# Thirteen weight slots and four high buffers in an eight-core decoder kernel that had twelve and five

## The chip, the cores and the metric

The kernel is one launch on the 8 cores of one Trainium2 chip. The time is that of the slowest core, in device microseconds (us). Every core works on 128 rows of tokens with all of the weights, and in float32: a matrix product is made exact enough by splitting each operand into a rounded part, here called high, and the difference from it, called low.

## The reference

Two consecutive layers of a decoder, run for a prompt of 512 positions and for eight samples of four new tokens that share the weights (width 1024):

```python
for i in range(DEPTH):                        # DEPTH = 2
    a = _rms(h, prm['norm_mix'][i])
    y = conv_mla_mixer(a) if i % 2 == 0 else chunk_gmlp_mixer(a)
    h = h + y
    h = h + _sqrelu_mlp(_rms(h, prm['norm_ffn'][i]), prm['w_ff1'][i], prm['w_ff2'][i])
    gate = jax.nn.sigmoid(_rms(h, prm['norm_ple'][i]) @ prm['w_ple_gate'][i])
    h = h + gate * (p[i] @ prm['w_ple'][i])
return _rms(h, prm['norm_f'])
...
def _sqrelu_mlp(a, w1, w2):                   # 1024 -> 4096 -> 1024
    hid = jnp.maximum(a @ w1, 0)
    return (hid * hid) @ w2
```

The mixer of layer 0 is a gated short convolution beside attention with 8 heads over a latent cache (rank 256): the keys and values of a head come out of the latent rows through `w_uk` and `w_uv`, the samples attend to 2048 cached positions each. The mixer of layer 1 is a gated product over chunks of 128 positions: `s = ws @ v` with `ws` the lower triangle of a 128 x 128 matrix for each of 8 groups (the "spatial weights"), then `(u * s) @ w_out`.

## The kernel before, in words

**The weight stream.** Projection weights from the output projection of layer 0 onwards come as 90 units of 128 x 2048 floats, 1 MB each (88 of them go through the splitting below). SP, the queue that issues transfers, loads them in order into SLOTS = 12 places (`slots`, lines 89 to 121 and 190). `FIRST` names, for each slot, the tile whose completion frees the place for its first unit, since the slots lie under data of the attention part; `order` in `plan_slots` says which slot takes the first unit, which the second, and so on; later a unit goes where the unit twelve before it was, once that is used up.

For each unit ScalarE (ACT) makes the rounded copy, high, in one of HIGHS = 5 buffers (`highs`, line 192; the copy itself is line 1122 in `split_highs`), VectorE (DVE) writes the difference, low, over the unit in its slot (line 1461 in `split_lows`), and TensorE (PE) makes twelve matmuls of 512 columns from it (lines 918 to 920: high by x_high, low by x_high, high by x_low, for four rows). Which buffer a unit gets is `high_of` (line 428). Apart from the first ones a copy waits for the unit that used its buffer before, five back (line 1104); the first ones wait for the last reader of the data that lies under them.

**The order of the work.** Each engine has one program, an order written out by hand, and executes it strictly. The stages that take weight units are, with the names of their tiles: o (output projection of layer 0), f0 (first half of the MLP), g0 (its long second half), t0 (the gate, with e0 for the layer's embedding), vv, uu and oc (the mixer of layer 1), then f1, g1, t1.

- In the f stages tiles go in pairs. A tile is copied by ScalarE with the Relu (lines 1205 and 1208), the even one squared by VectorE (line 1592) and the odd one by ScalarE (1209), turned by PE (line 847, `turn_hidden`, called after the last row of certain units, lines 950 to 953), then split again for the g stage (`hidden_high`, line 1230, and `hidden_low`, line 1598). The copies and differences of weight units stand at fixed places between these steps (`feed_forward`, lines 1211 to 1225 for ScalarE, 1574 to 1592 for VectorE).
- Where a stage ends with a residual add (`boundary`, lines 1183 to 1191 for ScalarE, 1551 to 1572 for VectorE), VectorE adds the pieces to h (lines 1548 and 1550), PE turns them (line 840), ScalarE makes the high of the next input (line 1175) and VectorE its low (line 1560). Two copies of weight units stand ahead of the first pair of pieces and others between the two pairs:

```python
            split_highs(before)
            input_high(n, 0)
            input_high(n, 1)
            split_highs(between)
            input_high(n, 2)
            input_high(n, 3)
            squares(n)
```

- `squares` (line 1180) sums the squares for the next norm; VectorE's scale of the norm (lines 1566 and 1567) follows it.

**The part ahead of the stream**: attention. Keys (`keys_up`, lines 644 to 649) and values (lines 741 to 747) are float32 products of the latent rows `ckvT` with `wuk` and `wuv`, two matmuls of 512 columns for each tile. VectorE copies the turned cache rows of the first samples, `kp0` (positions) and the even half of the tiles `kl0j` (lines 1428 to 1435), ScalarE the odd half. The order at the end of this part for ScalarE (lines 1154 to 1167) is: the copy for unit 1, the exponentials of the context sums, `turned(6)` and `turned(7)`, the first half of the mixer's output (x_high), the rows `o_rows` of the samples, then copies 2 to 4, then the second half of x_high. VectorE makes `n_scale` and `weighted`, the weights that mix the samples' past and new parts (lines 1523 to 1526). PE multiplies them on line 569.

**GpSimd** (POOL) gathers the cached pages and multiplies the spatial weights `spw` with their triangle `tri` (lines 533 and 534), where they are needed only in layer 1.

**Places.** `full_room` holds first x, then the mixer's output Y and the queries qT, then the fifth high buffer (as part of `input_room`); `sqc_room` belongs to the queries' norm (lines 213 to 224 and 230 to 233).

## Time and profile before

| | |
|---|---|
| median of 3 runs | 408.26 us (407.84 to 409.95) |
| the profiled execution | 408.47 us |
| its span (slowest core, core 0) | 406.6 us; the other cores 401.8 to 406.5 |
| PE busy | 384.2 us, 94% of the span |
| PE loading weights (PEld, beside PE) | 304.3 us |
| VectorE busy | 318.9 us, 78% |
| ScalarE busy | 258.9 us, 64% |
| GpSimd busy | 24.8 us |
| moved by DMA | 117.83 MB, mean 290 GB/s |
| mean granted TensorE clock | 0.981 of full speed on core 0 |

The span runs from the first to the last instruction of one execution, recorded on the slowest core. An engine that is busy 94% of the time is not therefore the one to speed up: what decides is which wait ends last at each place. In the rows further down, "psum<-high,x_high" is an instruction that writes psum and reads the other two, "x4" are four of them, and "[1.14 <-PE psum L920]" says that the engine was idle for 1.14 us before it and what ended that idle time.

### The profile page before, as it was taken

Reading aid. Unit: us, or ns where it says so; the run is one execution under the profiler, and the core shown is the slowest. Engines: PE = TensorE matmul, PEld = TensorE weight load, DVE = VectorE, ACT = ScalarE, POOL = GpSimd, SP = SyncE. Lnnn points to the kernel's source line nnn. Section 1 sums busy time; section 2 is a strip of 40 time slices with the busy share of each in tenths; the row PEclk is TensorE's granted clock in tenths of the full one; section 3 lists DMA queues with packets and bytes.
Section 4 is the critical chain, followed back from the end, with each engine's and each line's share of the span. In section 5 each row is a group of like instructions: output and inputs, shape, how many; then the busy total and the mean of one; then the engine's idle time right before and its main releaser. Section 6 shows DMA issues by size and latency. Waiting matters only on the chain.

```text
span 406.6 us, 5500 instructions; the slowest of 8 cores (401.8 to 406.6 us)
## 1 busy us (share of the span) xinstructions
PE 384.2 (94%) x2081; PEld 304.3 (75%) x2081; DVE 318.9 (78%) x367; ACT 258.9 (64%) x286; POOL 24.8 (6%) x40
## 2 busy tenths in 40 slices
PE   9999999999989959999999999999979999999992
PEld 8769975565867748888888868777758888888871
DVE  2836473778886998999988779889998999988752
ACT  1351041566355957898776877997867889677632
POOL 3003030000010020000000011200000000000011
PEclk9999999999989989999999999999989999999997
DMA  7999998175699999999999999999999999999001
GB/s 206 323 345 330 331 337 288 47 268 207 204 282 357 299 276 341 343 338 346 337 339 348 318 345 343 330 353 326 292 355 346 352 340 301 323 352 343 24 2 52
DMA packets 18874, 117.83 MB, mean 290 GB/s; under 512 B 2136, under 2 KB 3192, under 8 KB 6304
## 3 DMA queue, kind: packets, MB, share of 16 engines
q1 hardware_dynamic: 17440, 112.33, 82.3%
q0 software_dynamic: 1264, 4.89, 3.8%
q8 instruction: 17, 0.28, 0.3%
q10 hardware_dynamic: 144, 0.26, 0.2%
q14 instruction: 9, 0.07, 0.1%
HBM read 116.75 MB, written 0.72 MB: 289 GB/s over the span
## 4 chain that ended last, share of the span: by engine, by line
PE 68%; DVE 19%; issue 4%; ACT 4%; DMA 2%; SPq 1%; DVEq 0%; POOL 0%; ACTq 0%; POOLq 0%
PE psum L569 18%; PE psum L918 15%; PE psum L920 15%; PE psum L919 15%; DVE low L1461 10%; ACT high L1122 2%; DMA slot_room<-in_xc 2%; PE psum L847 2%; DVE x_low L1560 1%; PE psum L696 1%; DVE scratch L1592 1%; DVE slot_room L1435 1%; DVE high_room L1411 1%; DVE h L1548 1%; DVE high_room L1417 1%
## 5 line engine op out<-in xcount | busy, mean ns | idle before, releaser
L1461 DVE TENSOR_TENSOR low<-slot_room,high 128x2048 fp32r<-128x2048 f32 x88 | 199.3, 2289 | 11.7 <-ACT high L1122 7.3
L1122 ACT ACTIVATE high<-slot_room 128x2048 fp32r<-128x2048 f32 x88 | 167.6, 1915 | 34.9 <-PE psum L920 31.0
L918 PE MATMUL psum<-high,x_high 128*128 128x512 f32 x216 | 90.3, 418 | 3.6 <-DVE x_low L1560 1.6
L919 PE MATMUL psum<-low,x_high 128*128 128x512 f32 x216 | 86.2, 399 | 0.0
L920 PE MATMUL psum<-high,x_low 128*128 128x512 f32 x216 | 86.1, 399 | 0.0
L918 PEld LDWEIGHTS psum<-high,x_high 128*128 128x128 f32 x216 | 41.4, 192 | 15.6 <-issue 6.6
L918 PE MATMUL psum<-high,hid_high 128*128 128x512 f32 x128 | 50.6, 395 | 0.0
L920 PE MATMUL psum<-high,hid_low 128*128 128x512 f32 x128 | 49.9, 390 | 0.0
L919 PE MATMUL psum<-low,hid_high 128*128 128x512 f32 x128 | 49.8, 389 | 0.0
L920 PEld LDWEIGHTS psum<-high,x_low 128*128 128x128 f32 x216 | 41.7, 193 | 9.3
L919 PEld LDWEIGHTS psum<-low,x_high 128*128 128x128 f32 x216 | 41.6, 193 | 7.4 <-issue 0.2
L920 PEld LDWEIGHTS psum<-high,hid_low 128*128 128x128 f32 x128 | 24.0, 188 | 5.1
L919 PEld LDWEIGHTS psum<-low,hid_high 128*128 128x128 f32 x128 | 24.1, 188 | 4.7
L918 PEld LDWEIGHTS psum<-high,hid_high 128*128 128x128 f32 x128 | 24.0, 188 | 4.7
L569 PE MATMUL psum<-x_room,slot_room 128*128 128x132 f32 x192 | 22.3, 276 | 0.0
L569 PEld LDWEIGHTS psum<-x_room,slot_room 128*128 128x128 f32 x192 | 21.9, 190 | 0.0
L569 PE MATMUL psum<-slot_room 128*128 128x128 f32 (+1 forms) x80 | 20.6, 406 | 0.4 <-issue 0.4
L540 POOL TENSOR_SCALAR small<-small 128x1 f32<-128x1 f32 x4 | 5.5, 1370 | 232.9 <-ACT scratch L1180 226.2
L1175 ACT ACTIVATE x_high<-psum,input_room 128x128 fp32r<-128x128 f32 x40 | 12.3, 364 | 8.9 <-PE psum L840 8.7
L847 PE MATMUL psum<-fixed,scratch 128*128 128x128 f32 x64 | 10.1, 282 | 6.3 <-DVE scratch L1592 6.3
L569 PEld LDWEIGHTS psum<-slot_room 128*128 128x128 f32 x80 | 11.2, 191 | 6.3 <-issue 6.3
L847 PEld LDWEIGHTS psum<-fixed,scratch 128*128 128x128 f32 x64 | 8.2, 146 | 9.1 <-issue 7.3
(240 smaller groups left out, 425.2 us busy)
## 6 DMA issues: line engine op xcount, KB each, us to landing
slot_room<-in_weights SPq DMA_DIRECT2D x96, 1024.0 KB, 11.6
slot_room<-in_xc SPq DMA_DIRECT2D x3, 512.0 KB, 9.9
slot_room<-in_wq SPq DMA_DIRECT2D x1, 1536.0 KB, 13.5
slot_room<-in_wuq SPq DMA_DIRECT2D x1, 1536.0 KB
slot_room<-in_wkv SPq DMA_DIRECT2D x2, 576.0 KB, 6.2
scratch<-in_tables SPq DMA_DIRECT2D x1, 512.0 KB, 20.1
slot_room<-in_wuk SPq DMA_DIRECT2D x1, 512.0 KB, 14.9
slot_room<-in_wuv SPq DMA_DIRECT2D x1, 512.0 KB, 16.2
```

Of the source, the lines that this page charges most:

```text
L540: step(pool.tensor_scalar(t_rstd(n), n_ss(n), 1.0 / D, EPS, ALU.mult, ALU.add))
L569: return pe.matmul(out, lhs, rhs, start=i == 0, stop=i == n - 1)
L696: ins = pe.transpose(bank(t)[:, P * u:P * u + P], page_rows[s][j][:, u, P * c:P * c + P], ident)
L847: ins = pe.transpose(bank(t)[:, P * k:P * k + P], x[:, P * k:P * k + P], ident)
L918: pe.matmul(out, high[:, row, :], w_high[:, k, :], start=row == 0, stop=False)
L919: pe.matmul(out, high[:, row, :], w_low[:, k, :], start=False, stop=False)
L920: ins = pe.matmul(out, low[:, row, :], w_high[:, k, :], start=False, stop=last and k == 3)
L1122: act.activation(high_of(i)[:], unit_of(i), ACT.Copy).then_inc(high_ready, 1)
L1175: ins = act.activation(x_high[USED[n]][:, c, :], bank(t)[:, P * k:P * k + P], ACT.Copy, scale=gain(n, c))
L1411: step(dve.tensor_tensor(probs[:, hd % 2, :], bank(t), mask, ALU.add), free(t))
L1417: dve.tensor_scalar(probs[:, hd % 2, :], probs[:, hd % 2, :], s_inv(hd), None, ALU.mult).then_inc(probs_ready, 1)
L1461: dve.tensor_tensor(low_of(i)[:], unit_of(i), high_of(i)[:].bitcast(F), ALU.subtract).then_inc(low_ready, 1)
```

## The change

Twelve slots become thirteen and five high buffers four. The thirteenth slot lies in `full_room`, where the fifth high buffer lay; that buffer goes. A rounded copy now waits for the unit four back. Two slots take their first unit after an earlier tile (slot 4 after "sA1" instead of "oL1", slot 10 after "k3" instead of "sy"), and the order of the first slots follows that. To clear them, `s_probsT` moves into `full_room` and `wuv` into `sqc_room`; SP waits for the context sums before it loads `wuv`.

The four value tiles and key tiles 2 and 3 are made of halves: high by high, high by low and low by high, six matmuls each in place of two in float32. ScalarE makes the three highs (`ckvT_high`, `wuv_high`, `wuk_high`), VectorE the three lows (`up_low`). ScalarE takes over the copy of the positions `kp0` and of key tile `kl030`.

The first copies of weight units wait for other tiles: unit 1 for "oL1" and what stood with it, unit 2 for "y3", unit 3 for "sy". ScalarE's copy of unit 1 moves from ahead of the context exponentials to behind the first half of x_high, `o_rows` goes ahead of that half, and ScalarE makes `n_scale` and `weighted`. The product of `spw` with the triangle moves from GpSimd to VectorE, into the long stage of layer 0 (one more difference of a unit is put ahead of it there).

```diff
@@ -86 @@
-SLOTS, HIGHS = 12, 5
+SLOTS, HIGHS = 13, 4
...
-FIRST = {0: "sA0", 1: "sA0", 2: "sA1", 3: "sA1", 4: "oL1", 5: "q1", 6: "cv3", 7: "cv3", 8: "s7", 9: "y3", 10: "sy", 11: "k3"}
+FIRST = {0: "sA0", 1: "sA0", 2: "sA1", 3: "sA1", 4: "sA1", 5: "q1", 6: "cv3", 7: "cv3", 8: "s7", 9: "y3", 10: "k3", 11: "k3", 12: "o0"}
 def released_by(i):
@@ -104 @@
 def plan_slots():
-    order = [5, 0, 1, 11, 2, 3, 8, 6, 7, 4, 9, 10]
+    order = [5, 0, 1, 10, 11, 2, 3, 4, 8, 6, 7, 9, 12]
@@ -165 @@
-        slot_room = sb("slot_room", [P, SLOTS * UNIT])
+        slot_room = sb("slot_room", [P, (SLOTS - 1) * UNIT])
@@ -187 @@
-        slots = [slot_room[:, UNIT * i:UNIT * (i + 1)] for i in range(SLOTS)]
-        lows = [halved(f"low{i}", "slot_room", UNIT * i, UNIT) for i in range(SLOTS)]
-        highs = [halved(f"high{i}", "high_room", UNIT * i, UNIT) for i in range(4)] + [halved("high4", "input_room", N_GAINS, UNIT)]
+        slots = [slot_room[:, UNIT * i:UNIT * (i + 1)] for i in range(SLOTS - 1)] + [full_room]
+        lows = [halved(f"low{i}", "slot_room", UNIT * i, UNIT) for i in range(SLOTS - 1)] + [halved("low12", "input_room", N_GAINS, UNIT)]
+        highs = [halved(f"high{i}", "high_room", UNIT * i, UNIT) for i in range(HIGHS)]
@@ -215 @@
-        s_probsT = part(2 * 4 * P).rearrange("p (s u r) -> p s u r", s=NS, u=4)
...
-        wuk, wuv = rows3(part(2 * H * NOPE), 2), rows3(part(2 * H * VD), 2)
+        wuk = rows3(part(2 * H * NOPE), 2)
...
+        wuk_high, wuv_high, wuv_low, ckvT_high, ckvT_low = (
+            halved(n, "slot_room", 5 * D + D * i, 2, KEYS) for i, n in enumerate(("wuk_high", "wuv_high", "wuv_low", "ckvT_high", "ckvT_low")))
+        wuk_low = halved("wuk_low", "slot_room", 8 * UNIT + 4 * KEYS + 4 * H * VD, 2, H * NOPE)
@@ -229 @@
+        wuv = rows3(sqc_room, 2)
@@ -250 @@
+        s_probsT = full_room[:, D:2 * D].rearrange("p (s u r) -> p s u r", s=NS, u=4)
@@ -425 @@
-        high_of = lambda i: highs[split_of[i] if split_of[i] < 4 else (0, 4, 1, 2, 3)[(split_of[i] - 4) % HIGHS]]
+        high_of = lambda i: highs[(0, 2, 3, 1)[split_of[i] % HIGHS]]
         def across(x, n, axis=2):
@@ -466 @@
+            sp.wait_ge(xc_sum_ready, NCTX)
...
             conv_unit(5)
@@ -530 @@
-            pool.wait_ge(gmlp_loaded, 32)
-            step(pool.tensor_tensor(spw, spw, across(tri[:], GR, 1), ALU.mult), gmlp_masked)
...
             def token_scale(n, count):
@@ -641 @@
+            def split_products(t, high, low, other_high, other_low):
+                for k in range(2):
+                    pe.matmul(bank(t), high(k), other_high[:, k, :], start=k == 0, stop=False)
+                    pe.matmul(bank(t), high(k), other_low[:, k, :], start=False, stop=False)
+                    ins = pe.matmul(bank(t), low(k), other_high[:, k, :], start=False, stop=k == 1)
+                close(t, ins)
             def keys_up(i):
-                t = f"k{i}"
+                t, some = f"k{i}", slice(P * i, P * i + P)
                 open_tile(t)
+                if i >= 2:
+                    pe.wait_ge(up_lows_ready, 3)
+                    return split_products(t, lambda k: wuk_high[:, k, some], lambda k: wuk_low[:, k, some], ckvT_high, ckvT_low)
@@ -740 @@
             for b in range(4):
...
-                for k in range(2):
-                    ins = mm(bank(f"V{b}"), ckvT[:, k, P * b:P * b + P], wuv[:, k, :], k, 2)
-                close(f"V{b}", ins)
+                some = slice(P * b, P * b + P)
+                pe.wait_ge(up_lows_ready, 2)
+                split_products(f"V{b}", lambda k: ckvT_high[:, k, some], lambda k: ckvT_low[:, k, some], wuv_high, wuv_low)
@@ -1100 @@
-                    if n > HIGHS or n == 4:
-                        wait_released(act, released_by(SPLITS[n - HIGHS if n > 4 else 0]))
+                    if n >= HIGHS:
+                        wait_released(act, released_by(SPLITS[n - HIGHS]))
                     elif n == 0:
...
-                        full("sA1")
-                    elif n == 2:
                         full("oL1")
...
+                    elif n == 2:
+                        full("y3")
...
-                        full("y3")
-                    elif n == 5:
-                        act.wait_ge(x_ready, 4)
+                        full("sy")
...
             def x_split_high(buffer, first, n, x):
...
-            turned_keys(0, [(j, 1) for j in range(4)])
+            def turned_positions(s):
+                t = f"kp{s}"
+                full(t)
+                step(act.activation(keysT[s][1], bank(t), ACT.Copy), kp_ready, free(t))
+            full("q1")
+            act.wait_ge(ckvT_ready, 4)
+            act.activation(ckvT_high[:], ckvT, ACT.Copy).then_inc(up_highs_ready, 1)
+            turned_positions(0)
+            turned_keys(0, [(0, 1), (1, 1), (2, 1), (3, 0), (3, 1)])
+            act.wait_ge(attw_loaded, 48)
+            act.activation(wuv_high[:], wuv, ACT.Copy).then_inc(up_highs_ready, 1)
...
             odd_keys(1)
+            act.activation(wuk_high[:], wuk, ACT.Copy).then_inc(up_highs_ready, 1)
@@ -1151 @@
             exponentials(7)
-            split_highs(1)
...
             turned(7)
-            act.wait_ge(conv_ready, NCH)
-            x_split_high(0, 0, 4, Y[:, 0:4, :])
             for s in range(NS):
...
+            full("cc")
+            step(act.activation(n_scale, bank("cc")[:, 0:4], ACT.Copy), free("cc"))
+            for s in range(NS):
+                step(act.activation(weighted[:, s, :], select, ACT.Copy, scale=n_scale[:, 2 * s:2 * s + 1]), weighted_ready)
+            act.wait_ge(conv_ready, NCH)
+            x_split_high(0, 0, 4, Y[:, 0:4, :])
             split_highs(4)
@@ -1425 @@
-            def turned_keys(s):
+            def turned_positions(s):
...
-                for j in range(4):
+            def turned_keys(s, some):
+                for j in some:
...
-            turned_keys(0)
+            halves = [(ckvT_low, ckvT_high, ckvT), (wuv_low, wuv_high, wuv), (wuk_low, wuk_high, wuk)]
+            def up_low(i):
+                low, high, whole = halves[i]
+                dve.wait_ge(up_highs_ready, i + 1)
+                dve.tensor_tensor(low[:], whole, high[:].bitcast(F), ALU.subtract).then_inc(up_lows_ready, 1)
+            turned_keys(0, range(3))
+            up_low(0)
+            up_low(1)
...
             even_keys(1)
...
+            up_low(2)
             full("ql")
             for s in range(NS):
@@ -1487 @@
             outputs(0)
-            turned_keys(1)
+            turned_positions(1)
+            turned_keys(1, range(4))
@@ -1520 @@
             conv_rows(3)
-            full("cc")
-            step(dve.tensor_copy(n_scale, bank("cc")[:, 0:4]), free("cc"))
-            for s in range(NS):
-                step(dve.tensor_scalar(weighted[:, s, :], select, n_scale[:, 2 * s:2 * s + 1], None, ALU.mult), weighted_ready)
             x_split_low(0, 0, 4, Y[:, 0:4, :], 2)
@@ -1605 @@
                 hidden_low(l, 7)
+                if l == 0:
+                    split_lows(first + 8)
+                    dve.wait_ge(gmlp_loaded, 32)
+                    dve.tensor_tensor(spw, spw, across(tri[:], GR, 1), ALU.mult).then_inc(gmlp_masked, 1)
                 boundary(n, f"g{l}_", t_inv(1 if l == 0 else 4), first + 16, (first + 17, first + 19))
             def add_gated(l, j, squares=False):
```

## Rows read from the trace of the kernel before

**Rows 1.** Chain of work that ended last, by engine (page part 4).

```profile
PE 68%; DVE 19%; issue 4%; ACT 4%; DMA 2%; SPq 1%; DVEq 0%; POOL 0%; ACTq 0%; POOLq 0%
```

**Rows 2.** Windows, core 0: us, engines' busy times, PEclk, DMA share, GB/s.

```profile
118.00:121.00 3.00, 3.00 (x9) 2.20 (x7) 2.85 (x3) 1.82 (x2) 0.00 (x0) 0.50 1.02 272
180.00:230.00 50.00, 50.00 (x227) 41.30 (x226) 44.10 (x28) 38.12 (x28) 0.00 (x0) 1.00 0.99 341
```

**Rows 3.** Waits of core 0, whole span: us in total, times, longest us.

```profile
ACT high L1122 <- PE psum L920: 31.0, 38, 1.7
```

**Rows 4.** Waits of core 2, from 300 to 407 us.

```profile
ACT high L1122 <- DMA slot_room<-in_weights: 12.2, 9, 2.7
```

**Rows 5.** Timeline of core 0, PE, around 60 us: start, duration.

```profile
58.42 5.39 PE L569 MATMUL psum<-slot_room 128*128 128x512 f32 x12 [0.37 <-issue]
```

**Rows 6.** Timeline, ACT and DVE, end of the long stage, layer 0.

```profile
222.50 1.92 ACT L1122 ACTIVATE high<-slot_room 128x2048 fp32r<-128x2048 f32 x1 [0.80 <-PE psum L920]
225.16 1.00 DVE L1550 SCALAR_TENSOR_TENSOR h<-psum,small,h 128x256 f32<-128x256 f32 x2 [1.14 <-PE psum L920]
225.22 1.92 ACT L1122 ACTIVATE high<-slot_room 128x2048 fp32r<-128x2048 f32 x1 [0.80 <-PE psum L920]
...
227.05 1.24 ACT L1175 ACTIVATE x_high<-psum,input_room 128x128 fp32r<-128x128 f32 x4
```

**Rows 7.** Timeline, ACT, DVE and PE, hidden tiles 4 and 5 of layer 0.

```profile
165.49 0.57 ACT L1230 ACTIVATE hid_high<-psum 128x512 fp32r<-128x512 f32 x1
165.96 1.91 ACT L1122 ACTIVATE high<-slot_room 128x2048 fp32r<-128x2048 f32 x1
...
166.09 0.69 DVE L1598 TENSOR_TENSOR hid_low<-psum,hid_high 128x512 fp32r<-128x512 f32 x1 [0.67 <-ACT hid_high L1230]
...
166.93 2.29 DVE L1461 TENSOR_TENSOR low<-slot_room,high 128x2048 fp32r<-128x2048 f32 x1
...
167.76 0.59 ACT L1230 ACTIVATE hid_high<-psum 128x512 fp32r<-128x512 f32 x1
...
168.89 1.92 ACT L1122 ACTIVATE high<-slot_room 128x2048 fp32r<-128x2048 f32 x1 [0.54 <-PE psum L920]
...
174.07 0.60 PE L847 MATMUL psum<-fixed,scratch 128*128 128x128 f32 x4
```

**Rows 8.** Timeline, POOL, DVE and PE, first hidden tile of layer 0.

```profile
145.34 2.94 POOL L534 TENSOR_TENSOR spw_room<-spw_room,tri 128x1024 f32<-128x1024 f32 x1 [31.11 <-DMA spw_room<-in_spw]
...
146.00 2.83 DVE L1592 TENSOR_TENSOR scratch<-scratch 128x512 f32<-128x512 f32 x1
...
148.97 1.09 PE L847 MATMUL psum<-fixed,scratch 128*128 128x128 f32 x4 [4.23 <-DVE scratch L1592]
```

**Rows 9.** Timeline, DVE, first hidden tile of layer 1.

```profile
299.90 0.69 DVE L1592 TENSOR_TENSOR scratch<-scratch 128x512 f32<-128x512 f32 x1
```

**Rows 10.** Timeline, PE and ACT, first stage (o).

```profile
115.95 1.05 PE L569 MATMUL psum<-spw_room 128*128 128x32 f32 x8 [1.21 <-ACT spw_room L1164]
...
121.52 1.91 ACT L1122 ACTIVATE high<-slot_room 128x2048 fp32r<-128x2048 f32 x1 [1.70 <-PE psum L920]
...
123.34 0.61 ACT L1126 ACTIVATE x_high<-input_room 128x512 fp32r<-128x512 f32 x1
```

**Rows 11.** Timeline, DVE, first stage (o): the samples' outputs.

```profile
122.52 0.25 DVE L1534 TENSOR_SCALAR spw_room<-psum,fixed 128x32 f32<-128x32 f32 x1 [1.13 <-PE psum L569]
```

**Rows 12.** Timeline, ACT, from the mixer of layer 1 into its feed-forward.

```profile
282.26 1.92 ACT L1122 ACTIVATE high<-slot_room 128x2048 fp32r<-128x2048 f32 x1 [0.41 <-PE psum L920]
...
286.02 1.92 ACT L1122 ACTIVATE high<-slot_room 128x2048 fp32r<-128x2048 f32 x1
287.84 1.35 ACT L1175 ACTIVATE x_high<-psum,input_room 128x128 fp32r<-128x128 f32 x4
289.09 1.05 ACT L1180 ACTIVATE scratch<-h 128x1024 f32<-128x1024 f32 x1
```

**Rows 13.** Timeline, PE, same place.

```profile
285.77 0.48 PE L918 MATMUL psum<-high,x_high 128*128 128x512 f32 x1
```

More of the change, by code:

```diff
@@ L340, in build @@
         ckvT_ready = sem("ckvT_ready")
+        up_highs_ready = sem("up_highs_ready")
+        up_lows_ready = sem("up_lows_ready")
         kp_ready = sem("kp_ready")
@@ L391, in build @@
         block = ctx.enter_context(nc.Block())
-        shared = {s.name for s in bank_free + [V_ready, kl_ready, hidden_ready]}
+        shared = {s.name for s in bank_free + [V_ready, kp_ready, kl_ready, hidden_ready]}
         def stepper(engine, done):
```

## The prediction

> **What bounds the kernel now.** I first read the chain that ended last: most of it is PE, then DVE [rows 1]. So the question is who feeds PE, stretch by stretch. In the long products PE is never idle, while DVE and ACT have some room and the DMA engines look full [rows 2]. The sum of the waits then says what ScalarE waits for before it makes a rounded copy (line 1122): on core 0 it is PE, 38 times, which means a high buffer that is not yet free, and no wait for landing weights is listed [rows 3]. On core 2, by contrast, nine such copies wait for landing weights after 300 us [rows 4]. So this is a pipeline of three engines that runs just in time on five high buffers, with the weight stream close behind it. The two DMA facts are the case for the thirteenth slot, and the 38 waits the case against giving up a buffer.
>
> I make the sum for core 0 of the profiled execution: 408.47 us, of which 406.6 are its span (the runs' median is 408.26, 0.2 below).
>
> **Part by part.**
>
> *Values and two key tiles from halves.* Twelve float32 passes of 512 columns take 5.39 us with the last one's tail, 0.43 each [rows 5], so a tile of two matmuls (four passes) costs 1.72. A product of halves advances at the pace of a weight unit, 2.72 us for twelve matmuls (the starts 222.50 and 225.22 [rows 6]), so six cost 1.36 and a tile wins 0.36. Four value tiles and key tile 2 lie on PE's path: 1.8 us. Key tile 3 does not count, because there ScalarE's exponentials are later than PE. The first value tile must wait for the halves of the values: I get the same start as before, since ScalarE now has the copies of the positions and of one more key tile, two half-size rounded copies and key 0 ahead, and VectorE two differences of about 1.2 us (an estimate: half of 2.29 [rows 7]). Term: **-1.8**; bounds -2.5 (the start is earlier as well) and +0.5 (the halves are 2.3 later). The Trainium skill (FP8 and Floating Point Precision, TensorE Precision Notes) counts four passes through the array for a true float32 matmul. By that count six passes against eight would win 0.43 a tile, and this term would be -2.2; the trace agrees with the four (it records a float32 matmul as two of 0.43) and differs in the gain, since a matmul of halves takes 0.23 here and not 0.215.
>
> *The mask of the spatial weights leaves GpSimd.* On core 0 GpSimd's product stands beside the squaring of the first hidden tile, which takes 2.83 instead of the 0.69 of its twin in layer 1, and PE waits 4.23 for it [rows 8, 9]. Term: **-2.1**, bounds -2.2 and 0 (on another core the product may meet work with cover). On VectorE the same product is an estimated 1.2 (half of 2.29, for half the elements), in a stretch where VectorE idles 5.9 of 50 [rows 2] and its differences are made well ahead of PE; without that cover it costs 1.2.
>
> *Weights by ScalarE, and the order of the first copies.* The two mixing weights move off VectorE, so PE's wait of 1.21 for the rows [rows 10] should shrink to about 0.3. But the second rounded copy is no longer made early, and the attention half of the mixer output (line 1126 at 123.34) now stands behind two of them: number 3, which waits for tile "sy", and number 4. "sy" was full at 122.5 [rows 11]; I put it at 121.0, as PE need not fall to its lower clock after a shorter wait (it was at 0.50 from 118 to 121 [rows 2]). Two copies take 3.8, each 1.91 as in [rows 10], so the half follows at 124.95 instead of 123.34, and PE, which needs it for the third unit, is as late. Term: **+1.6**; bounds 0 and +3.0 (with the half clock "sy" stays at 122.4).
>
> *Four high buffers, inside the hidden loop.* A copy now waits for the unit four back instead of five, so its release is one unit later. Take tiles 4 and 5 of layer 0 [rows 7]. The copy at 165.96 has to wait for what released the next one, 168.89. Its followers keep their distances: the hidden tile's rounded copy 1.80 later, its difference 0.60 after that, the next weight difference 0.84 later, the square follows when that one has run, 2.2 after its start, and takes 0.69 [rows 9], the turn starts 0.14 after its end (as 148.83 to 148.97 [rows 8]). That is 175.2, where PE made this turn at 174.07: 1.1 us a pair, PE idle. Three pairs of each layer pay it (the first belongs to the terms on the changes of stage): **+6.6**; bounds +3 and +9.
>
> *Four buffers, where the stage changes from the long product to the gate.* The copies begin one unit apart [rows 6]. One unit later, the difference that precedes the residual add ends at 226.75 instead of 224.03 (the add at 225.16 comes after 1.14 of idle time), so the add moves to 226.75, about 1.6 late, of which PE's own distance to the turns covers 0.5: it waits 1.1. The copy that stood at 225.22 now waits for the very unit that holds these turns: from 229.5 to 231.4. Behind it in ScalarE's queue stand the pieces of the next input, 231.45 instead of 227.05, and PE waits another 1.1. The second pair of pieces is 2.5 late for the same reason, and the gate's copies in front of them make it **+3.3** at the next stage (the last 0.8 an estimate). Bounds +1 and +5. At the same place of layer 1 no further stage follows: **+2.4**, bounds +1 and +4.
>
> *Four buffers, from the mixing layer into layer 1's feed-forward.* Before its first input pieces ScalarE makes one copy, at 282.26 [rows 12]. It now needs the last unit of the output projection, whose end shows as the next unit's first matmul, 285.77 [rows 13]. With some 0.5 of lateness from this layer's own copies and 0.2 for the hand-over that is 286.5, the pieces come at 288.5, PE's next unit at about 289.95, 4.2 late. The copy ahead of the second pieces, at 286.02, in turn needs that unit, which takes 3.0 with the turns in it: 293.0, and the pieces start at 294.9 instead of 287.84. They take 1.35, the norm's squares behind them 1.05 [rows 12], the read-out of the sum, VectorE's two small instructions and the hand-overs an estimated 1.3: 298.6. Only then come VectorE's three differences, 6.7 together (2.29 each with a small overlap), so the square stands at 305.3 instead of 299.90 [rows 9]: **+5.4**. Bounds +3.5 and +7.
>
> *Priced at nothing.* The thirteenth slot and the earlier issue of two units: core 0 waits for no landing. If a copy did, each unit in advance would be worth one unit's time. SP's new wait for the context sums stands behind its wait for the first convolution tile, whose product PE issues after it has used these sums; the values, the turned weights, the last convolution unit and all main units queue behind it, and GpSimd's gathers wait for the first two. So it has long been met; without that it would hold all of these.
>
> Sum: 408.47 - 1.8 - 2.1 + 1.6 + 6.6 + 3.3 + 5.4 + 2.4 = **423.9**, say 424.
>
> **The rivals.**
>
> *The weight stream sets the pace (the other sign).* If a copy's landing ends later than its buffer's release, the buffer costs nothing and the earlier slots pay. The place is line 1122 after 300 us, as on core 2; the point is where the wait for landing becomes the longer one. Then only the gains stand: 408.47 - 1.8 - 2.1 = 404.6. For it speaks the DMA share of 0.99 [rows 2] and the 12.2 us [rows 4]; against it core 0's 31.0 us for buffers [rows 3], and that each stall of PE above lets the stream get further ahead. The Trainium skill (SBUF — State Buffer, A bandwidth-pool intuition that's wrong (but worth ruling out)) says that HBM is almost always the end-to-end bottleneck, and by that this rival would be the forecast; here the waits of core 0 disagree and those of core 2 agree.
>
> *The hidden loop has cover.* If ScalarE or VectorE get ahead between pairs, the 6.6 go and the changes of stage stay: 417.3. For it: ScalarE idles 11.9 of 50 [rows 2]. Against: the order of each queue is fixed, and the copy stands in front.
>
> *PE's clock falls in the new waits.* From 118 to 121, after the wait of 1.21, the granted clock is 0.50 [rows 2], the lower of PE's two levels (1.2 and 2.4 GHz), and after the wait of 4.23 a turn takes 1.09 instead of 0.60 [rows 7, 8]. If that follows the new waits too, it is +1.4 at the first stage (its upper bound) and somewhere between nothing and a unit's 2.72 at each of two changes of stage; 1.7 each makes 428.7.
>
> *The costs are hidden and the gains too*: 408, no change. Nothing but the idle shares speaks for it.
>
> **How the numbers follow.** Forecast 0.55, hidden loop covered 0.18, falling clock 0.15, stream 0.07, no change 0.05. The range 412 to 430 takes in the forecast with the bounds of its terms, and the two rivals beside it: all the low ends together make 412.3, and of the high ends, 13 together, about half is taken. Without the other cases, the forecast's own range is 416 to 430. A measurement of this kernel can tell about 0.5%, 2 us, from no change. Faster by more than that: 0.07; within it: 0.05; slower: 0.88.
>
> **What would show it.** Right: ScalarE's waits for PE on line 1122 grow far beyond 31.0; PE gets a wait of about 1.1 before every second hidden turn (line 847), and of 2 to 4 before the first unit of layer 1's feed-forward; GpSimd's line 534 is gone and the square at its place takes 0.69; each value tile takes 0.36 less. Wrong: copies on line 1122 that wait for landings rather than PE, or hidden turns without a wait. If PE's gaps are as forecast and the total is not, the error is in the clock or in the first stage.

## The result, and the profile after

The change takes 424.92 us (median of four runs, 424.50 to 425.49), the kernel before 408.36 beside it (407.84 to 409.95): slower, ratio 1.039 [1.035, 1.044]. The forecast was 424, from a sum of 423.9. The profiled execution took 425.49. In a few executions of the runs further down one die (four of the cores) had a lower granted clock and the time was some per cent longer; the medians here take in all executions, the ratios leave those out.

The chain that ended last (the page's part 4, by engine; on the slowest core, which is core 1 here and was core 0 before) moved towards ScalarE and VectorE; compare [rows 1]:

```profile
PE 58%; DVE 22%; ACT 10%; issue 5%; DMA 2%; SPq 1%; DVEq 0%; POOL 0%; ACTq 0%; POOLq 0%
```

The sum of the waits on core 0 of the changed kernel (us in total, times, longest) shows what the engines wait for:

```profile
ACT high L1140 <- PE psum L941: 63.1, 66, 3.8
...
PE psum L868 <- DVE scratch L1634: 10.0, 8, 2.1
...
PE psum L939 <- DVE x_low L1602: 6.2, 6, 3.3
```

ScalarE waits for a high buffer 66 times, 63.1 us, where it was 38 times and 31.0 [rows 3]. No core's copies wait for landing weights any more, where core 2 had nine such waits [rows 4] and core 5, over its whole span, twelve of 15.9 us. The run with twelve slots below has none either, so it is not the thirteenth slot that ended them. PE's stalls, which let the weight stream get ahead, would explain both.

In the profiled execution the slowest core is another one than before (the view of cores: span, mean granted clock):

```profile
core 0: 419.1 us, clock 0.986
core 1: 423.4 us, clock 0.979
```

Which core is slowest changes: in the four executions it is core 1, 7, 0 and 2, and core 0 itself spans 419.1 to 422.5. In the profiled execution core 0, on which the forecast's sum was made, is 12.5 slower than before. Where these 12.5 lie is read from the starts of the units' first matmuls on core 0, before and after:

| place (core 0) | forecast | measured |
|---|---|---|
| attention, up to the first weight unit | -1.8 | -1.73 |
| first stage (o), to the first unit of f0 | +1.6 | +1.59 |
| mask off GpSimd: first hidden tile | -2.1 | -1.95 |
| hidden loop, six pairs | +6.6 | +6.94 |
| long stage to gate, layer 0 | +3.3 | +2.10 |
| mixer of layer 1 to its feed-forward | +5.4 | +3.98 |
| long stage to gate, layer 1 | +2.4 | +1.80 |
| sum, to the last weight unit | +15.4 | +12.73 |

Within the long stages nothing is lost: in layer 0 the changed kernel is 1.36 behind at the stage's first unit and still 1.36 at its fifteenth.

**The hidden loop.** The timeline of core 0 of the changed kernel, tiles 4 and 5 of layer 0 (start, duration, engine and line):

```profile
161.26 0.63 PE L868 MATMUL psum<-fixed,scratch 128*128 128x128 f32 x4 [0.97 <-DVE scratch L1634]
...
167.92 1.92 ACT L1140 ACTIVATE high<-slot_room 128x2048 fp32r<-128x2048 f32 x1 [0.78 <-PE psum L941]
...
169.75 0.58 ACT L1263 ACTIVATE hid_high<-psum 128x512 fp32r<-128x512 f32 x1
...
170.35 0.69 DVE L1640 TENSOR_TENSOR hid_low<-psum,hid_high 128x512 fp32r<-128x512 f32 x1
...
171.19 2.29 DVE L1506 TENSOR_TENSOR low<-slot_room,high 128x2048 fp32r<-128x2048 f32 x1
...
173.40 0.68 DVE L1634 TENSOR_TENSOR scratch<-scratch 128x512 f32<-128x512 f32 x1
174.23 0.63 PE L868 MATMUL psum<-fixed,scratch 128*128 128x128 f32 x4 [0.97 <-DVE scratch L1634]
```

These are the links of the forecast's chain [rows 7]: the copy 167.92 waits for its buffer, the hidden tile's copy follows 1.83 later, its difference 0.60 after that, the weight difference 0.84 later, the square 2.21 after its start, the turn 0.15 after its end. From one such turn to the next it is 12.97 here. In the kernel before (its timeline, the turn two ahead of that of rows 7) it is 11.85:

```profile
162.22 0.60 PE L847 MATMUL psum<-fixed,scratch 128*128 128x128 f32 x4
```

So this pair costs 1.12, of which the listed idle time shows 0.97; the six pairs together cost 6.94, 1.16 each.

**The mask.** Timeline of core 0, first hidden tile of layer 0 (answers to [rows 8]):

```profile
145.86 0.68 DVE L1634 TENSOR_TENSOR scratch<-scratch 128x512 f32<-128x512 f32 x1
...
146.69 0.63 PE L868 MATMUL psum<-fixed,scratch 128*128 128x128 f32 x4 [2.06 <-DVE scratch L1634]
```

The square takes 0.68 instead of 2.83, and PE's wait falls from 4.23 to 2.06, what its twin in layer 1 has. Of these 2.17 the stage keeps 1.95. In both kernels a stretch at half the granted clock lies here (0.50 from 149.0 to 151.5 before, from 148.0 to 151.0 after). The turn, 1.09 before, now runs ahead of it, and the unit behind the turn takes 4.78 instead of 4.23.

**The mixer of layer 1 into its feed-forward** (timeline of core 0; answers to [rows 12, 13]):

```profile
289.58 1.91 ACT L1140 ACTIVATE high<-slot_room 128x2048 fp32r<-128x2048 f32 x1 [1.85 <-PE psum L941]
291.39 1.13 ACT L1208 ACTIVATE x_high<-psum,input_room 128x128 fp32r<-128x128 f32 x4
...
292.79 0.47 PE L939 MATMUL psum<-high,x_high 128*128 128x512 f32 x1 [3.31 <-DVE x_low L1602]
...
296.34 1.92 ACT L1140 ACTIVATE high<-slot_room 128x2048 fp32r<-128x2048 f32 x1 [3.83 <-PE psum L941]
...
298.17 1.12 ACT L1208 ACTIVATE x_high<-psum,input_room 128x128 fp32r<-128x128 f32 x4
299.17 1.07 ACT L1213 ACTIVATE scratch<-h 128x1024 f32<-128x1024 f32 x1
...
300.75 6.70 DVE L1506 TENSOR_TENSOR low<-slot_room,high 128x2048 fp32r<-128x2048 f32 x3
...
307.36 0.69 DVE L1634 TENSOR_TENSOR scratch<-scratch 128x512 f32<-128x512 f32 x1
```

The copy that stands ahead of the pieces waits 1.85, the one between the pairs 3.83, and PE stands still for 3.31. Everything on core 0 is already 3.46 later here than before (the first unit of the output projection of this layer). The square, which was at 299.90 [rows 9], is 7.46 later, so 7.46 - 3.46 = 4.0 come from this change of stage.

**The clock.** Core 1 has two stretches at half the granted clock that core 0 has not (windows of core 1: us, PE, PEld, DVE, ACT, POOL busy, PEclk, DMA share, GB/s):

```profile
126.00:129.00 3.00, 2.80 (x7) 2.26 (x8) 2.25 (x2) 1.02 (x1) 0.00 (x0) 0.50 0.00 0
297.00:300.00 3.00, 3.00 (x11) 2.31 (x10) 3.00 (x2) 0.00 (x0) 0.00 (x0) 0.50 0.98 320
```

The first comes with PE's wait of 2.34 in the first stage, which ends at 126.2 on this core, the second behind the wait of 3.31, which ends at 295.5. They make the two stages 1.44 and 1.55 longer than on core 0; a first unit that starts 1.17 later makes up nearly all the rest of the 4.3 between the two spans.

### The profile page after: what moved, and what is told of

Its sections match the earlier page's. It is cut to its first block, busy times and chain, and to the rows that moved or that the text cites. A ratio compares the mean times of both kernels' runs of the same rounds, so it can differ in the third digit from the quotient of the medians.

```text
span 423.4 us, 5539 instructions; the slowest of 8 cores (418.7 to 423.4 us)
## 1 busy us (share of the span) xinstructions
PE 387.2 (91%) x2093; PEld 307.7 (73%) x2093; DVE 320.1 (76%) x366; ACT 263.6 (62%) x294; POOL 22.3 (5%) x39
## 4 chain that ended last, share of the span: by engine, by line
PE 58%; DVE 22%; ACT 10%; issue 5%; DMA 2%; SPq 1%; DVEq 0%; POOL 0%; ACTq 0%; POOLq 0%
PE psum L578 15%; DVE low L1506 12%; PE psum L939 12%; PE psum L941 11%; PE psum L940 11%; ACT high L1140 8%; DMA slot_room<-in_xc 2%; PE psum L868 2%; DVE slot_room L1470 1%; DVE scratch L1634 1%; DVE x_low L1602 1%; DVE hid_low L1640 1%; PE psum L861 1%; PE psum L750 1%; PE psum L656 1%
## 5 line engine op out<-in xcount | busy, mean ns | idle before, releaser
L1506 DVE TENSOR_TENSOR low<-slot_room,high 128x2048 fp32r<-128x2048 f32 x82 | 185.9, 2289 | 11.3 <-ACT high L1140 7.8
L1140 ACT ACTIVATE high<-slot_room 128x2048 fp32r<-128x2048 f32 x82 | 156.6, 1918 | 59.3 <-PE psum L941 56.6
L939 PE MATMUL psum<-high,x_high 128*128 128x512 f32 x216 | 91.7, 425 | 11.5 <-DVE x_low L1602 6.7
L1640 DVE TENSOR_TENSOR hid_low<-psum,hid_high 128x512 fp32r<-128x512 f32 x16 | 11.1, 692 | 17.0 <-ACT hid_high L1263 16.4
L1602 DVE SCALAR_TENSOR_TENSOR x_low<-psum,input_room,x_high 128x128 fp32r<-128x128 f32 x40 | 11.2, 343 | 9.7 <-ACT x_high L1208 9.6
L1140 ACT ACTIVATE high<-input_room 128x2048 fp32r<-128x2048 f32 x6 | 11.5, 1919 | 8.1 <-PE psum L941 8.0
## 6 DMA issues: line engine op xcount, KB each, us to landing
scratch<-in_tables SPq DMA_DIRECT2D x1, 512.0 KB, 20.1
```

Source lines behind the costliest of these rows:

```text
L939: pe.matmul(out, high[:, row, :], w_high[:, k, :], start=row == 0, stop=False)
L1140: act.activation(high_of(i)[:], unit_of(i), ACT.Copy).then_inc(high_ready, 1)
L1506: dve.tensor_tensor(low_of(i)[:], unit_of(i), high_of(i)[:].bitcast(F), ALU.subtract).then_inc(low_ready, 1)
L1602: ins = dve.scalar_tensor_tensor(x_low[USED[n]][:, c, :], bank(t)[:, P * k:P * k + P], gain(n, c), x_high[USED[n]][:, c, :].bitcast(F), AL ...
L1640: step(dve.tensor_tensor(hid_low[:, some, :], rows3(bank(t), QUAD), hid_high[:, some, :].bitcast(F), ALU.subtract), hid_ready, free(t))
```

## The experiments

The twelve runs lay on three chips, four on each. There the kernel before took 414.5, 414.3 and 414.6, 1.5% more than on the first chip, and the change, on the third of them, 426.7. So the ratios below are to the kernel before on the same chip; waits and starts of stages are compared from trace to trace. Why the base differs from chip to chip stays open.

**Five buffers in the change.** Edit:

```diff
-SLOTS, HIGHS = 13, 4
+SLOTS, HIGHS = 12, 5
...
-                    if n >= HIGHS:
-                        wait_released(act, released_by(SPLITS[n - HIGHS]))
+                    if n > HIGHS or n == 4:
+                        wait_released(act, released_by(SPLITS[n - HIGHS if n > 4 else 0]))
```

> The change with twelve slots and five high buffers, as before; the halves, the mask on VectorE, the weights on ScalarE and the order of the first copies stay. If the fourth buffer's absence is the cause, the waits of 0.97 before six hidden turns and the 3.31 before layer 1's feed-forward go, and what is left is the time before less 1.7 (early part) and 2.2 (mask) plus 1.6 to 3.0 (first stage): 406 to 408. Rival, the other parts cost the time (order of the first copies, wuv's later load): 415 or more, with the 0.97 waits still there.

Measured: 410.87, ratio 0.994 [0.991, 0.998] to the kernel before. The waits before the hidden turns are gone (timeline of core 0; there is no idle time in brackets), the 3.31 too:

```profile
172.28 0.60 PE L868 MATMUL psum<-fixed,scratch 128*128 128x128 f32 x4
```

With the five buffers back the cost is gone, though the change's other parts but the slot have stayed. The absolute number was missed by 3; the base is 6 higher on that chip. Copies wait for landings again, as they did on most cores of the kernel before; core 3, in its sum of the waits:

```profile
ACT high L1143 <- DMA slot_room<-in_weights: 11.7, 9, 2.0
```

**Four buffers alone**, in the kernel before:

```diff
-SLOTS, HIGHS = 12, 5
+SLOTS, HIGHS = 12, 4
```

> The kernel before with four high buffers and nothing else changed (twelve slots, GpSimd's mask, float32 values). If the buffer is the cause: six waits of about 1 before hidden turns (5.8), about 2 at each end of a long stage (4.0), 3.5 to 5.5 from the mixer of layer 1 into its feed-forward: 421 to 425. Rival, the buffer costs only together with the change's own order of the copies: within 3 of 408.

Measured: 424.27, ratio 1.025 [1.020, 1.029]. The same six waits of 0.97 and the 3.31 are there. Giving up one buffer costs 2.5% here, the whole change 2.9% [2.2, 3.4] on another of these chips (the last run below). So the buffer makes most or all of the loss. The other parts, slot left out, gain 0.6% with five buffers (the run above); with four no gain of theirs shows.

**The thirteenth slot left out**:

```diff
-SLOTS, HIGHS = 13, 4
+SLOTS, HIGHS = 12, 4
```

> The change with the thirteenth slot left unused (units go round over twelve), four high buffers. If the slot is worth nothing because no copy waits for a landing: 425, within 0.8. Rival, the stream is close behind and the slot pays: 427 or more, with waits for landing weights on the copies.

Measured: 426.52, ratio 1.030 [1.024, 1.036], beside 426.72 and 1.029 for the change on another chip with the same base. The number lies 0.7 above the expected band, but the rival's sign is missing: no copy on any core waits for a landing. Stage by stage core 1 of this run stands within 0.5 of core 0 of the change. With four buffers in these orders the slot buys nothing. This run and the one with five buffers have the same chip and twelve slots each, and differ in the buffer alone: 1.030 against 0.994, some 15 us.

**Hidden copies first.** ScalarE's copies of hidden tiles and its Relu go ahead of the weight copy that waits:

```diff
                     split_highs(first + 4)
                     if j:
                         hidden_high(l, j - 2)
-                    split_highs(first + 5)
-                    if j:
                         hidden_high(l, j - 1)
-                    split_highs(first + 6)
+                    split_highs(first + 5)
                     relus(l, j)
-                    split_highs(first + 7)
+                    split_highs(first + 6)
                     relus(l, j + 1)
+                    split_highs(first + 7)
```

> The change, with ScalarE's order in the feed-forward stages turned round: the rounded copies of the hidden tiles and the Relu copies go ahead of the copy of a weight unit that has to wait for its buffer. If that copy's place in the queue makes the waits of 0.97, all six go: 425 - 5.8 = 419. Rival, the wait is for the buffer's unit itself and moves into the next difference or matmul: 424 to 425, with a wait of about 1 before the units instead.

Measured: 424.24, ratio 1.025 [1.021, 1.030], a miss. The waits shrank only to 0.80. The timeline of core 0 says why:

```profile
169.56 2.29 DVE L1505 TENSOR_TENSOR low<-slot_room,high 128x2048 fp32r<-128x2048 f32 x1
...
171.77 0.68 DVE L1639 TENSOR_TENSOR hid_low<-psum,hid_high 128x512 fp32r<-128x512 f32 x1
...
172.15 0.60 ACT L1238 ACTIVATE scratch<-psum 128x512 f32<-128x512 f32 x1 [0.74 <-PE psum L941]
...
172.60 2.29 DVE L1505 TENSOR_TENSOR low<-slot_room,high 128x2048 fp32r<-128x2048 f32 x1
...
174.81 0.69 DVE L1633 TENSOR_TENSOR scratch<-scratch 128x512 f32<-128x512 f32 x1
...
175.64 0.63 PE L868 MATMUL psum<-fixed,scratch 128*128 128x128 f32 x4 [0.80 <-DVE scratch L1633]
```

The Relu copy is done at 172.75, but VectorE squares it at 174.81: its own order puts the difference of a weight unit (172.60) first, and PE starts that unit only at 179.2.

**Square first as well**, on VectorE:

```diff
-                    split_lows(first + 5)
                     dve.wait_ge(relu_ready, 4 * l + j // 2 + 1)
                     dve.tensor_tensor(by_token[0], by_token[0], by_token[0], ALU.mult).then_inc(hidden_ready, 1)
                     split_lows(first + 6)
```

> The run before it with the hidden tiles' copies first left six waits of 0.80 where 0 was expected, so the theory is now: VectorE's fixed order (a difference of a weight unit ahead of the square) keeps the wait alive once ScalarE is out of the way. Here the square also goes ahead of that difference. Theory: the six waits go (5.8), and so do the two of 2.06 before the first hidden turn of each layer (4.1): 424.5 - 9.9 = 414.6. Rival, the buffer's release itself is too late: waits reappear before units (low not ready), 421 or more.

Measured: 418.81, ratio 1.012 [1.008, 1.015]. All six waits went, and both of 2.06; but the time stayed 4 above the expected 414.6. The spans show two groups (view of cores):

```profile
core 0: 413.6 us, clock 0.983
core 1: 408.8 us, clock 0.996
...
core 4: 414.7 us, clock 0.987
```

and the timeline of core 4, at the gate of layer 0, what holds the slower group:

```profile
235.14 1.92 ACT L1140 ACTIVATE high<-slot_room 128x2048 fp32r<-128x2048 f32 x1 [3.86 <-DMA slot_room<-in_weights]
...
241.53 0.47 PE L939 MATMUL psum<-high,x_high 128*128 128x512 f32 x1 [3.79 <-DVE x_low L1601]
```

A copy between the two pairs of pieces now waits 3.86 for a landing, the next one another 1.27, and the pieces behind them with them. At this place the weight stream has become the one that is late, on the four slower cores above all (PE waits 2.42 to 3.79 there, on the others 0.60 to 1.73).

**Input pieces first.** The change with the waiting copy behind the pieces:

```diff
-                boundary(n, first + 18, first + 20)
+                boundary(n, first + 17, first + 19)
...
-            boundary(4, first + 11, first + 12)
+            boundary(4, first + 10, first + 11)
```

> The change, with ScalarE's pieces of the next input ahead of the one copy that waits for its buffer at each end of a long stage and from the mixer into the feed-forward of layer 1. If the place of that copy in the queue makes these waits: 3.31 becomes 0.3, the waits of 0.56 and 0.57 at the gate go, those of 0.81 stay (they come from the residual add), and with the half clock after 3.31 gone as well: 418 to 420. Rival: the copy that is now later delays its difference and PE waits as long for that: 424.

Measured: 419.29, ratio 1.015 [1.010, 1.020]; as expected. PE's waits for the low part of the next input fall from 6.2 in six to (sum of the waits, core 0):

```profile
PE psum L939 <- DVE x_low L1602: 1.6, 3, 0.9
```

**All orders, with four and with five buffers.** In both, these edits together, and in the first stage the second half of the mixer's output ahead of copies 3 and 4:

```diff
-            split_highs(4)
+            split_highs(2)
             act.wait_ge(y_whole, 1)
             x_split_high(0, 4, 4, Y[:, 4:8, :])
+            split_highs(4)
```

> Thirteen slots and four buffers with all orders turned round: hidden tiles first, square first, input pieces first, and in the first stage the second half of the mixer's output ahead of copies 3 and 4. Sum of the parts from 424.5: -9.9, -5, -1.3 = 408. If the weight stream is what then sets the pace: waits for landing weights on the copies, and no gain over five buffers.

> Twelve slots and five buffers with the same orders. From the 410.9 of five buffers with the change's orders: the two waits of 2.06 go (4.1), 1.3 in the first stage: 405.5 if the copies' landings leave room. Rival, the stream sets the pace in five buffers: waits for landings grow past the 12 us seen there, and the time stays at 408 to 411.

Measured: 415.02 with thirteen slots and four buffers, ratio 1.003 [1.000, 1.006]; 409.41 with twelve and five, ratio 0.990 [0.987, 0.994]. Expected were 408 and 405.5; in both the rival, the stream, takes the rest of the gain. Copies wait for landings on every core: on core 0 20 of them, 21.0 us, with five buffers, and 12, 16.7 us, with four (30 and 32.0 us on core 3). The rounded copy of the last unit, which waits for its landing on core 0 in both, starts there at 383.7 with thirteen slots and at 383.3 with twelve; on the other cores it starts later with thirteen (383.0 to 389.8 against 374.3 to 382.2). So no gain of the slot shows here either, but these two runs differ in the buffer too. On core 0 of the run with five, one long wait of PE is left (timeline):

```profile
372.21 1.91 ACT L1143 ACTIVATE high<-slot_room 128x2048 fp32r<-128x2048 f32 x1 [2.04 <-DMA slot_room<-in_weights]
...
376.99 0.66 PE L861 MATMUL psum<-fixed,h 128*128 128x128 f32 x2 [5.54 <-DVE h L1595]
```

The residual add at the end of layer 1's long stage stands behind the difference of a gate unit that landed at 372.2, though the tile that it adds was done at 368.6.

**The add ahead of late units**, with five buffers and all orders (VectorE's line; ScalarE's copies there move likewise):

```diff
-                boundary(n, f"g{l}_", t_inv(1 if l == 0 else 4), first + 16, (first + 17, first + 19))
+                boundary(n, f"g{l}_", t_inv(1 if l == 0 else 4), first + (16, 14)[l], (first + (17, 16)[l], first + (19, 18)[l]))
```

> Five buffers with all orders, and at the end of layer 1's long stage VectorE's residual add and the next pieces stand ahead of the copies and differences of the gate's units, which land late there. If the 4.4 to 5.5 that PE waits before this turn come from that order: 409.4 - 4 = 405. Rival: the last unit's landing (383 us in the run before) sets the end whatever the order: 408 to 410.

Measured: 405.21 (402.69 to 405.53), ratio 0.976 [0.972, 0.981] to the kernel before, which took 414.56 on that chip, and 5% below the change there. It beats both kernels. The wait before the turn is gone, so this wait came from the order of the queue and not from the landing alone.

**The mask back on GpSimd**, lines as in the kernel before:

```diff
+            pool.wait_ge(gmlp_loaded, 32)
+            step(pool.tensor_tensor(spw, spw, across(tri[:], GR, 1), ALU.mult), gmlp_masked)
```

> The change with the mask of the spatial weights back on GpSimd. If it meets the square of the first hidden tile: that square takes 2.8 instead of 0.7 and the wait before its turn is 4.2 instead of 2.06, 427. Rival: it meets a difference with cover, 425, no measurable difference.

Measured: 428.32 (426.89 to 429.67) beside 426.72 (424.73 to 427.61): the ranges overlap. Neither place was right. GpSimd's product comes later than in the kernel before, since its operand lands later, and meets a weight difference of VectorE ahead of the next waiting turn: timeline of core 1,

```profile
159.41 2.41 POOL L545 TENSOR_TENSOR spw_room<-spw_room,tri 128x1024 f32<-128x1024 f32 x1 [44.70 <-DMA spw_room<-in_spw]
159.74 4.23 DVE L1508 TENSOR_TENSOR low<-slot_room,high 128x2048 fp32r<-128x2048 f32 x1
...
164.71 0.63 PE L870 MATMUL psum<-fixed,scratch 128*128 128x128 f32 x4 [2.91 <-DVE scratch L1636]
```

The difference beside it takes 4.23 instead of 2.29. On seven of eight cores PE's wait is 2.17 to 2.91 instead of 0.97; on core 0, where the product ran while VectorE mostly idled, it stays at 0.98. So the move off GpSimd is worth 1.2 to 1.9 on those seven cores.

**Float32 values and keys again** (`split_products` and the highs and lows for it left out):

> The change with the values and key tiles 2 and 3 as float32 products again (no halves). If the halves won 1.25 to 1.8 ahead of the first unit: the first unit starts that much later, 426 to 427. Rival: the first unit waits for another thing (the samples' rows) and nothing moves, 425.

Measured: 426.35 (424.84 to 426.83) beside 426.72: no difference in the total. By the traces of core 0 the first unit starts 0.54 later, counted from PE's first turn of the cached latent rows (61.44 after it, 60.90 in the change, 62.79 in the kernel before). Expected were 1.25 to 1.8, a miss.

**The change on the third of these chips**:

> The change itself, on the chip of the other three runs, as their base: 424.9 if it does not depend on the weight stream of the chip it runs on; 428 or more if it does.

Measured: 426.72, ratio 1.029 [1.022, 1.034], between the two values expected. It moved by 0.4% between two chips, the kernel before by 1.5%. That the kernel before waits longer for landings there would explain it and fits its five-buffer relative above, but it is not shown: no trace of it was taken on these chips.

## Why the prediction came out

**The main cause was right, in place and in mechanism.** Giving up the fifth buffer makes the loss; the copy that waits one unit longer stands in front of other work in ScalarE's queue. The hidden loop was priced at 1.1 a pair and costs 1.16.

**The three changes of stage were sized too high**, by 3.2 together. At the mixer of layer 1 the step that failed most is the estimate of 1.3 for the read-out of the sum, VectorE's two small instructions and the hand-overs: from the end of the squares (299.17 + 1.07) to the first difference (300.75) it is 0.5. The pieces ahead of the squares take 0.35 less than was put: the squares start 1.00 after them, not 1.35. Up to there the chain came out: the second pieces were put at 294.9 and come at 298.17 - 3.46 = 294.7, though two errors cancel on the way (PE's first unit came 0.6 earlier than put, at 292.79 - 3.46 = 289.33, and took 3.7, not 3.0). At the gates of both layers the turns wait 0.81 rather than 1.1, and the next unit 0.56 more rather than 1.1.

**What filled the gap is the rival of the clock**, which had 0.15 and was priced at 1.4 and 1.7 for two of its places. On core 1 two stretches at half clock cost 1.44 and 1.55. So 424 was met by a sum that is 2.7 too high for core 0, and by a slowest core that pays 4.3 which the sum left out. That the two errors nearly cancel is luck: the mechanism is shown by the runs, and the closeness of the total says little about the sizes.

**The early part was right in its sum only**, again by luck. Of the -1.73 the halves give 0.54, not 1.8. Each value tile advances 0.34 faster, nearly as priced (1.82 from one to the next, 2.16 before), but the step "the same start as before" failed: PE waits 0.85 for the halves (timeline of core 0 of the change), and 4 x 0.34 - 0.85 leaves 0.5:

```profile
62.15 0.47 PE L656 MATMUL psum<-wuv_high,ckvT_high 128*128 128x512 f32 x1 [0.85 <-DVE wuv_low L1477]
```

Two other parts make up for it. The products of the first key tiles before that start 0.87 earlier after that same turn, in the run without halves too. The copies of key rows that ScalarE took over, priced at nothing, may do it; no run takes them back alone. And the rows' wait of 1.21 [rows 10] fell to 0.1.

**The first stage** came out at +1.59 on core 0 by the way that was forecast: the half of the mixer's output (123.44) stands behind copies 3 and 4, PE waits 2.32 for it, and its granted clock stays at 1.00 through the stage (timeline of core 0 of the change):

```profile
119.81 3.71 ACT L1140 ACTIVATE high<-slot_room 128x2048 fp32r<-128x2048 f32 x2 [2.07 <-PE psum L578]
123.44 0.61 ACT L1144 ACTIVATE x_high<-input_room 128x512 fp32r<-128x512 f32 x1
...
125.02 0.47 PE L939 MATMUL psum<-high,x_high 128*128 128x512 f32 x1 [2.32 <-DVE x_low L1514]
```

On core 1 it is +3.0, the size of the upper bound. But there the half clock comes with the new wait, as in the rival of the clock, and not ahead of "sy", as that bound had it.

**The stream.** The Trainium skill (SBUF — State Buffer, A bandwidth-pool intuition that's wrong (but worth ruling out)) has HBM as almost always the end-to-end bottleneck. In the change no copy on any core waits for a landing, so this trace does not agree. As the stalls are taken out, waits for landings come back: up to 20.1 us on core 6 with two orders turned round, 21.0 on core 0 with all orders and five buffers. Whether HBM itself makes those landings late no run here separates.

The Trainium skill (Perfetto Trace Analysis, Optimization Strategy) says that the same gap repeating on the engine that should be saturated can mean too few buffers. The 0.97 that repeats six times agrees. A second remedy beside the buffer is shown by the runs: the gaps go as well with four buffers when the two queues are reordered.

## What to carry to other kernels

In this kernel the buffer that the pipeline gave up was paid where the copy waiting for it stands ahead of unlike work in a fixed queue, not in the long steady products. Price it there: shift the copy to the release one unit later, keep the distances behind it, and see which engine stands still. And before paying with a buffer or adding one, look for an order that puts what PE needs next ahead of what can wait; with that order, ask which transfer is late next.

## What was not expected

The granted clock made two cores with the same instructions differ by 3 us: the same wait of 3.31 is followed by a half-clock stretch on core 1 and not at that place on core 0. And the mask on GpSimd stretched VectorE's work, by 2.1 us in the kernel before (a square of 2.83 instead of 0.69), and with the mask put back into the change by up to 1.9. The place moved with the landing of its operand, so its cost differs from core to core.
